# Split weights on one engine, feed-forward squares on ScalarE, and gates as a stacked fp32r pass

**Trace summary.** How to read it: one execution, slowest core, us unless ns; L and a number is a source line. 1 busy time by engine, 2 the same in 40 slices (tenths; PEclk the granted TensorE clock), 3 DMA queues, 4 the chain that set the end, 5 groups by cost and what they waited for, 6 DMA issues and landing times.

```text
span 3064.9 us, 43569 instructions
## 1 busy us (share of the span) xinstructions
PE 2908.5 (95%) x17565; PEld 2346.7 (77%) x17565; DVE 1817.9 (59%) x3092; ACT 1293.4 (42%) x2091; POOL 275.5 (9%) x148
## 2 busy tenths in 40 slices
PE   6999999999999999999999989999998998998998
PEld 4966554446777788785888758899997997987997
DVE  5457867653434777635587855698643555545554
ACT  3134321144443543325253155587554445334444
POOL 2000000000000000000000000000020442320442
PEclk7999999999999999999999999999999999989999
DMA  7312324323335222232223432455542663422662
GB/s 261 97 55 83 97 82 147 118 84 110 124 113 176 81 98 96 85 95 84 83 70 97 132 106 84 151 166 168 180 138 90 185 179 125 138 76 81 187 182 84
DMA packets 419626, 366.74 MB, mean 120 GB/s; under 512 B 20261, under 2 KB 392582, under 8 KB 419172
## 3 DMA queue, kind: packets, MB, share of 16 engines
q1 hardware_dynamic: 416928, 359.11, 38.0%
q0 software_dynamic: 1472, 4.47, 0.4%
q10 hardware_dynamic: 1028, 0.39, 0.1%
HBM read 360.80 MB, written 3.15 MB: 119 GB/s over the span
## 4 chain that ended last, share of the span: by engine, by line
PE 78%; DVE 10%; ACT 5%; issue 4%; DMA 2%; POOL 0%; SPq 0%; POOLq 0%; DVEq 0%; ACTq 0%
PE banks L921 7%; PE banks L1066 6%; PE banks L1068 6%; PE banks L1067 6%; PE banks L1194 5%; PE banks L935 4%; PE banks L937 4%; PE banks L936 4%; PE banks L1034 3%; PE banks L1460 3%; PE banks L1469 3%; ACT narrow_hi L1712 1%; PE banks L1335 1%; PE banks L1157 1%; PE banks L1158 1%
## 5 line engine op out<-in xcount | busy, mean ns | idle before, releaser
L2546 DVE TENSOR_TENSOR narrow_lo<-wring,narrow_hi 128x1024 fp32r<-128x1024 f32 (+1 forms) x212 | 269.0, 1271 | 375.1 <-ACT narrow_hi L1712 374.7
L1066 PE MATMUL banks<-operand_narrow,narrow_hi 128*128 128x256 f32 x1312 | 388.4, 296 | 22.1 <-POOL narrow_lo L891 9.3
L1712 ACT ACTIVATE narrow_hi<-wring 128x1024 fp32r<-128x1024 f32 (+2 forms) x312 | 309.0, 998 | 221.1 <-PE banks L1068 136.7
L891 POOL TENSOR_TENSOR narrow_lo<-wring,narrow_hi 128x1024 fp32r<-128x1024 f32 x100 | 251.5, 2518 | 1390.6 <-ACT narrow_hi L1712 1390.6
L1067 PE MATMUL banks<-operand_narrow,narrow_hi 128*128 128x256 f32 x1312 | 372.6, 284 | 0.0
L1068 PE MATMUL banks<-operand_narrow,narrow_lo 128*128 128x256 f32 x1312 | 372.6, 284 | 0.0
L1066 PEld LDWEIGHTS banks<-operand_narrow,narrow_hi 128*128 128x128 f32 x1312 | 251.6, 192 | 34.1 <-POOL narrow_lo L891 12.9
L1067 PEld LDWEIGHTS banks<-operand_narrow,narrow_hi 128*128 128x128 f32 x1312 | 251.9, 192 | 1.9 <-issue 0.2
L1068 PEld LDWEIGHTS banks<-operand_narrow,narrow_lo 128*128 128x128 f32 x1312 | 251.7, 192 | 0.0
L1460 PE MATMUL banks<-operand_a,wring 128*128 128x512 f32 (+1 forms) x512 | 174.2, 494 | 1.5 <-DVE conv_in L2808 1.5
L1066 PE MATMUL banks<-ff_h,narrow_hi 128*128 128x256 f32 x512 | 145.8, 285 | 2.6 <-DVE ff_h L3321 1.7
(11 more groups left out here) (500 smaller groups left out, 7014.6 us busy)
## 6 DMA issues: line engine op xcount, KB each, us to landing
wring<-in_w_in_dram SPq DMA_DIRECT2D x52, 1024.0 KB, 5.4
wring<-in_w_ada_dram SPq DMA_DIRECT2D x48, 1024.0 KB, 5.4
wring<-in_ffn_wup_dram SPq DMA_DIRECT2D x44, 1024.0 KB, 5.1
wring<-in_w_ff_in_dram SPq DMA_DIRECT2D x32, 1024.0 KB, 5.5
wring<-in_w_ff_out_dram SPq DMA_DIRECT2D x32, 1024.0 KB, 5.8
wring<-in_ffn_wdown_dram SPq DMA_DIRECT2D x32, 704.0 KB, 4.6
wring<-in_w_in_dram SPq DMA_DIRECT2D x36, 512.0 KB, 4.8
wring<-in_w_in_dil_dram SPq DMA_DIRECT2D x18, 1024.0 KB, 5.0
```

The source lines that it names most:

```text
L891: pool.tensor_tensor(NL[:, v % 4, 0:kn, :], w, NH[:, v % 4, 0:kn, :].bitcast(F32), ALU.subtract).then_inc(ev("narrow_lo_pool"), 1)
L1066: pe.matmul(out, wh, a[:, 0:SEQ], start=first, stop=False)
L1712: act.activation(dst, src, f, **kw).then_inc(*inc)
L2546: tt(NL[:, v % 4, 0:kn, :], w, NH[:, v % 4, 0:kn, :].bitcast(F32), ALU.subtract).then_inc(ev("narrow_lo"), 1)
```

**Starting point.**

- median of 3 runs: 3063.49 us (3062.54 to 3063.81)
- profiled execution: time, span: 3067.74 us, 3064.9 us
- TensorE matmul busy: 2908.5 us (95%), 17565 instructions
- VectorE busy: 1817.9 us (59%), 3092
- ScalarE busy: 1293.4 us (42%), 2091
- GpSimd busy: 275.5 us (9%), 148
- TensorE's share of the chain that ended last: 78%
- mean granted clock of TensorE: 0.978

**Task.**

```python
def reference(x, c, ctx, c_ctx, ...):
    x = first_block(x, c, ctx, c_ctx, ...)     # the trunk: two layers of gated linear attention, latent attention, convolution, gated FFN
    return second_block(x, p_2, positions_2, ...)
...
# first block, gates of the linear attention, pt = x @ w_in + b_in, cut in parts
    log_f = _heads(jax.nn.log_sigmoid((pt[4] @ p['gla_wa_f'] + p['gla_ba_f'])...) / GLA_TAU, GLA_HEADS)
    log_b = _heads(jax.nn.log_sigmoid((pt[5] @ p['gla_wa_b'] + p['gla_ba_b'])...) / GLA_TAU, GLA_HEADS)
...
# second block, layer i
        u = rms_norm(h, g_mix_pre[i])
        y = stick_breaking_attention(u, ...) if mixer == 0 else dilated_attention(u, ...)
        h = h + rms_norm(y, g_mix_post[i])
        u = rms_norm(h, g_ffn_pre[i])
        f = jnp.square(jax.nn.relu(u @ w_ff_in[i])) @ w_ff_out[i]
        h = h + rms_norm(f, g_ffn_post[i])
        gate = jax.nn.sigmoid(rms_norm(h, g_ple[i]) @ w_ple_gate[i])
        h = h + (p[i] @ w_ple[i]) * gate
```

**Change tried.** In the second block the low part of every weight is made on VectorE; GpSimd makes none. In the feed-forward there and in the last gate VectorE's turn at a weight comes one tile later than ScalarE's. The feed-forward's square is taken twice on ScalarE (once rounded to the high part, once in full) where VectorE squared and ScalarE copied. In the first block the gate ranks and gate weights are split, and high and low parts are stacked on 96 rows, so that one fp32r matmul per gate tile makes all three products. The weights' three copies are loaded by GpSimd's queue. In the first layer two key tiles come ahead of the gates. The backward running sum takes four VectorE instructions behind the scan in place of five, and more weights are split between gate tiles.

```diff
+    GW, _ = area(g_at, ("gate_w_parts", [P, 1024], F32R))
+    GRP, _ = area(td_at - 8192 - 64 - 2048, ("gate_rank_parts", [P, 512], F32R))
...
+    def z_splits(l):
+        return (1, 2, 4, 5, 6, 7) if l else (3, 4, 5, 6, 7)
...
-    def low_on_pool(v):
-
-        first = pl.narrow_first["sqk"]
-        return v >= first + 4 and v % 2 == 1
-
     def low_made(v):
-        return (ev("narrow_lo_pool") if low_on_pool(v) else ev("narrow_lo"),
-                sum(low_on_pool(i) == low_on_pool(v) for i in range(v + 1)))
+        return ev("narrow_lo"), v + 1
...
-        if l == 0:
-            pl.tiles(f"z{l}", 8)
-            cols_phase(f"k{l}", win, C_K, 512)
-        else:
-            pl.gemm(f"k{l}", [(cols_chunk(win, C_K), 2)], total=4)
-            pl.tiles(f"z{l}", 8)
-            pl.gemm(f"k{l}", [(cols_chunk(win, C_K + 256), 2)], lambda i: True, done=2)
+        pl.gemm(f"k{l}", [(cols_chunk(win, C_K), 2)], lambda i: l == 0, total=4)
+        pl.tiles(f"z{l}", 8)
+        pl.gemm(f"k{l}", [(cols_chunk(win, C_K + 256), 2)], lambda i: True, done=2)
...
+        def gate_weights(l):
+            pool.wait_ge(ev("zeroed"), l + 1)
+            for r in (0, 32, 64):
+                pool.dma_start(WA[r:r + 16, 0:512], a["gla_wa_f"][l]).then_inc(ev("gate_w_in"), 16)
+                pool.dma_start(WA[r + 16:r + 32, 512:1024], a["gla_wa_b"][l]).then_inc(ev("gate_w_in"), 16)
...
-        pool.memset(WA[0:32, :], 0.0).then_inc(ev("zeroed"), 1)
+        pool.memset(WA[0:96, :], 0.0).then_inc(ev("zeroed"), 1)
...
+        gate_weights(0)
...
         pool.wait_ge(*done(pl.last("down0")))
-        pool.memset(WA[0:32, :], 0.0).then_inc(ev("zeroed"), 1)
-        for v in range(len(pl.narrow)):
-            if low_on_pool(v):
-                _, w, kn = narrow_weights(v)
-                pool.wait_ge(ev("narrow_hi"), v + 1)
-                pool.tensor_tensor(NL[:, v % 4, 0:kn, :], w, NH[:, v % 4, 0:kn, :].bitcast(F32),
-                                   ALU.subtract).then_inc(ev("narrow_lo_pool"), 1)
+        pool.memset(WA[0:96, :], 0.0).then_inc(ev("zeroed"), 1)
+        gate_weights(1)
...
+            if l == 0:
+                for m in range(2):
+                    product3(F["k0"] + m, 0, key_halves, None if m else lambda k: pe.wait_ge(ev("keys_lo"), k + 1), 512)
             pe.wait_ge(*freed(F[f"gr{l}"]))
-            pe.wait_ge(ev("gate_w_in"), 32 * (l + 1))
+            pe.wait_ge(ev("gate_rank_hi"), 2 * (l + 1))
+            pe.wait_ge(ev("gate_w_lo"), l + 1)
             for m in range(8):
                 t = F[f"z{l}"] + m
                 start_tile(t)
-                pe.matmul(bank(t), WA[0:32, m * P:(m + 1) * P], GR[0:32, :],
+                pe.matmul(bank(t), GW[0:96, m * P:(m + 1) * P], GRP[0:96, :],
                           start=True, stop=True).then_inc(*made(t))
             pe.wait_ge(ev("keys_lo"), KD * (l + 1))
-            for m in range(2 * l, 4):
+            for m in range(2, 4):
                 product3(F[f"k{l}"] + m, l, key_halves, n=512)
...
-        def operand2(k, g, t, x_made, squared=0):
+        def operand2(k, g, t, x_made, first):
             act.wait_ge(*done(pl.last(a_before[k])))
             for m in range(KD):
                 x_made(m)
                 high(g, m)
-                if m >= squared:
-                    square(m)
+                square(m)
+            narrow(first, 4)
             deviation2(RS, t)
...
+            act.wait_ge(ev("gate_w_in"), 96 * (l + 1))
+            if l:
+                act.wait_ge(*done(pl.last("ln2_0")))
+            else:
+                act.wait_ge(*done(pl.last("xin")))
+            op(GW[0:96, :], WA[0:96, :], ACT.Copy, (ev("gate_w_hi"), 1))
             for m in range(KD):
                 act.wait_ge(ev("operand_a"), KD * 2 * l + m + 1)
                 op(KH[:, m, :], AF[:, m, :], ACT.Copy, (ev("keys_hi"), 1))
+            if l == 0:
+                split(n_split[0])
+                split(n_split[0])
+            t = F[f"gr{l}"]
+            act.wait_ge(*done(t))
+            for r in (0, 32):
+                op(GRP[r:r + 32, :], bank(t)[0:32, :], ACT.Identity, (ev("gate_rank_hi"), 1),
+                   bias=VEC[0:32, where[f"bgr{l}"]:where[f"bgr{l}"] + 1])
             split(n_split[0])
             split(n_split[0])
             log_table()
             for m in range(8):
-                if m == 4 or m == 6:
+                if m in z_splits(l):
...
-                    narrow(pl.narrow_first[f"ffin{l}.{h}"] + m, 4 if m < 2 else 3)
-                    act.wait_ge(ev("ff_full"), FT2 * l + 16 * h + m + 1)
+                    narrow(pl.narrow_first[f"ffin{l}.{h}"] + m, 4)
+                    act.wait_ge(*freed(F[f"ffin{l}.{h}"] + m))
                     if m == 0 and h:
                         act.wait_ge(pe_done["gemm"], pl.narrow_done[pl.narrow_first[f"ffout{l}.0"] + 15])
-                    op(HN[:, m, 0:SEQ], TD[:, 2 + m % 2, 0:SEQ], ACT.Copy, (ev("ff_hi"), 1))
+                    op(HN[:, m, 0:SEQ], TD[:, 2 + m % 2, 0:SEQ], ACT.Square, (ev("ff_hi"), 1))
+                    op(TD[:, 2 + m % 2, 0:SEQ], TD[:, 2 + m % 2, 0:SEQ], ACT.Square, (ev("ff_full"), 1))
...
                 n_narrow[0] += 1
-                if low_on_pool(v):
-                    continue
                 _, w, kn = narrow_weights(v)
                 dve.wait_ge(ev("narrow_hi"), v + 1)
                 tt(NL[:, v % 4, 0:kn, :], w, NH[:, v % 4, 0:kn, :].bitcast(F32), ALU.subtract).then_inc(ev("narrow_lo"), 1)
...
-                dve.wait_ge(ev("masks_in"), 16)
-                own(dve.tensor_copy(MK[:, :], TD.rearrange("p a n -> p (a n)")[:, 0:masks.shape[1]]))
-
+            def gate_weights():
+                dve.wait_ge(ev("gate_w_hi"), l + 1)
+                tt(GW[32:64, :], WA[32:64, :], GW[32:64, :].bitcast(F32), ALU.subtract).then_inc(ev("gate_w_lo"), 1)
+            if l:
+                gate_weights()
             for m in range(KD):
+                if l == 0 and m in (2, 5):
+                    lows(m // 5)
                 dve.wait_ge(ev("keys_hi"), KD * l + m + 1)
                 tt(KL[:, m, :], AF[:, m, :], KH[:, m, :].bitcast(F32), ALU.subtract).then_inc(ev("keys_lo"), 1)
             t = F[f"gr{l}"]
-            dve.wait_ge(*done(t))
-            ts(GR[0:32, :], bank(t)[0:32, :], VEC[0:32, where[f"bgr{l}"]:where[f"bgr{l}"] + 1], None,
-               ALU.add).then_inc(*free(t))
+            dve.wait_ge(ev("gate_rank_hi"), 2 * (l + 1))
+            stt(GRP[64:96, :], bank(t)[0:32, :], VEC[0:32, where[f"bgr{l}"]:where[f"bgr{l}"] + 1],
+                GRP[0:32, :].bitcast(F32), ALU.add, ALU.subtract).then_inc(*free(t))
+            if l == 0:
+                gate_weights()
+                lows(key_units(l) + 3)
             def keys(m0, m1):
...
                     t = F[f"k{l}"] + m
                     dve.wait_ge(*done(t))
...
+            if l == 0:
+                dve.wait_ge(ev("masks_in"), 16)
+                own(dve.tensor_copy(MK[:, :], TD.rearrange("p a n -> p (a n)")[:, 0:masks.shape[1]]))
             lows(key_units(l) + 1)
-            keys(0, 2 * l)
+            keys(0, 2)
...
+                    own(dve.tensor_copy(TD[:, 1, 0:2], cum.rearrange("p (s n) -> p s n", n=SEQ)[:, :, SEQ - 1]))
                     own(tt(TD[:, 0, :], TD[:, 0, :], TA[:, m % 2, :], ALU.subtract))
-                    own(dve.tensor_copy(TD[:, 1, 0:2], cum.rearrange("p (s n) -> p s n", n=SEQ)[:, :, SEQ - 1]))
-                    own(tt(cum, TD[:, 0, :], cum, ALU.subtract))
-                    own(ts(cum[:, 0:SEQ], cum[:, 0:SEQ], TD[:, 1, 0:1], None, ALU.add))
-                    ts(cum[:, SEQ:512], cum[:, SEQ:512], TD[:, 1, 1:2], None, ALU.add).then_inc(*free(t))
+                    own(stt(cum[:, 0:SEQ], TD[:, 0, 0:SEQ], TD[:, 1, 0:1], cum[:, 0:SEQ], ALU.add, ALU.subtract))
+                    stt(cum[:, SEQ:512], TD[:, 0, SEQ:512], TD[:, 1, 1:2], cum[:, SEQ:512], ALU.add,
+                        ALU.subtract).then_inc(*free(t))
                     dve.wait_ge(*freed(t))
-                if m == 4 or m == 6:
+                if m in z_splits(l):
                     lows(n_low[0])
             dve.wait_ge(*freed(F[f"z{l}"] + 7))
-            keys(2 * l, 4)
+            keys(2, 4)
...
                 def low_half(m):
                     dve.wait_ge(ev("ff_hi"), FT2 * l + 16 * h + m + 1)
+                    dve.wait_ge(ev("ff_full"), FT2 * l + 16 * h + m + 1)
                     tt(HN[:, m, SEQ:512], TD[:, 2 + m % 2, 0:SEQ], HN[:, m, 0:SEQ].bitcast(F32),
                        ALU.subtract).then_inc(ev("ff_h"), 1)
                 for m in range(16):
                     t = F[f"ffin{l}.{h}"] + m
                     x = TD[:, 2 + m % 2, 0:SEQ]
-                    narrow(pl.narrow_first[f"ffin{l}.{h}"] + m, 4 if m < 2 else 3)
+                    narrow(pl.narrow_first[f"ffin{l}.{h}"] + m, 3 if m else 4)
...
                     stt(x, bank(t, 0, SEQ), 0.0, RS, ALU.max, ALU.mult).then_inc(*free(t))
```

(21 more changed lines are left out.)

**Forecast.** The prediction took TensorE to bound the kernel at all three places the change touches. Its terms summed as 3063 - 11 - 3 - 8, about 3041 us, with a range of 3028 to 3054 us.

**After the run.** The edit saved 1.2% of the run time.

| | before | after |
|---|---|---|
| median | 3063.65 us (3062.54 to 3065.74, 4 runs) | 3028.63 us (3023.74 to 3031.61, 4 runs) |
| ratio | | 0.9879, 95% interval 0.9861 to 0.9897 |
| profiled span | 3064.9 us | 3029.3 us |

What follows compares the result with a forecast made beforehand.

Steps and rivals of the forecast that it cites:

- -11 us for the first trunk layer's gates: First gate stage: one fp32r pass saves about 10 us, denser TensorE work 2 to 3 more, some given back: -11 us.
- -3 us for the second's: Second trunk layer: gates take 2 to 4 us instead of 9.47; half counted because TensorE already waits for others: -3 us.
- -8 us for the second block: Second block: TensorE's 9.3 us of waits for GpSimd's low parts go, some return as waits for VectorE: -8 us.
- waits that come back as waits for VectorE: Second block: some of TensorE's 9.3 us of removed GpSimd waits return for VectorE, leaving -8 us.
- The strongest way to slower: Second block: VectorE falls behind TensorE, 100 moved low parts cost 0.3 us each; +30 against -14, about 3080 us; slower 0.03.
- VectorE's room: Second block: a TensorE tile of 2.9 us leaves VectorE room for one low part of 1.27 us.
- ScalarE's squares: Second block's feed-forward: VectorE loses 64 squares, which helps it take over 100 low parts; no separate size given.
- gate products in one fp32r pass: First layer: eight instructions at 0.30 us, 2.4 us in all, replace sixteen taking 12.73 us; about 10 us go.
- a clock kept up by two key tiles: First layer: two key products ahead of the gates fill the wait for gate ranks, worth 2 to 3 us more.
- the weights' low part: First gate stage: VectorE, busy 9.34 of 10 us, takes this on too, so some of the saving is given back.
- ScalarE's two weights: Second layer: ScalarE splits two weights after the gate ranks, not before; partly why only half was counted, -3 us.

**Why the prediction was right in direction and too small.**

The prediction was 3041 us as the sum of three terms: -11 us for the first trunk layer's gates, -3 us for the second's, -8 us for the second block. Measured were 3028.63 us, and by the traces of before and after -8.6, 0 and -26 us.

**The main cause** of the 35 us is the second block, where two parts of the change give most of it only together: all low parts on VectorE, and the order that lets VectorE take a weight one tile behind ScalarE. By the traces, from its first values to its last products, that block took 801.2 us before and 775.3 us after. All low parts on VectorE in the old order made it 851.4 us (the kernel 3114.06 us); the changed kernel with the old order put back took 837.9 us there (3093.67 us). The new order alone, with the low parts left on GpSimd and the squares on VectorE, took 794.2 us (3051.35 us), and with all low parts on VectorE in addition 775.8 us (3028.84 us).

**The term that failed is the second block's, -8 us for -26 us.** It was priced by the 9.3 us that TensorE's group shows as waits for GpSimd, with a part taken off for waits that come back as waits for VectorE. In the stretch of 801.2 us TensorE's waits for GpSimd were 10.2 us, and all of them left. But none came back: TensorE's other idle time fell too, by 7.4 us, mostly waits for VectorE, and its busy time by 8.3 us for the same matmuls, at a mean granted clock of 0.98 in place of 0.97. The prediction had no term for these 15.7 us. Behind them stand two costs that no wait for GpSimd shows:

- *GpSimd held VectorE up.* With 100 GpSimd subtractions added to the change that nobody waits for, the kernel took 3068.21 us, 40 us more. In its trace VectorE's low half of a hidden tile, an instruction of 0.42 us with two operands in SBUF, takes up to 2.64 us while a subtraction runs. The trace of the kernel before shows it as well, in the rotations of the second layer:

```profile
2627.19 2.93 POOL L891 TENSOR_TENSOR narrow_lo<-wring,narrow_hi 128x1024 fp32r<-128x1024 f32 x1 [2.33 <-ACT narrow_hi L1712]
2627.79 0.42 DVE L2636 TENSOR_TENSOR tmp_dve<-banks,b_sin 128x256 f32<-128x256 f32 x1
2628.12 2.29 DVE L2637 TENSOR_TENSOR b_qk<-b_qk,b_cos 128x256 f32<-128x256 f32 x1
```

  GpSimd's low part runs from 2627.19 to 2630.12. The VectorE instruction that reads PSUM (`banks`) takes 0.42 us in the middle of it; the next, with two operands in SBUF, takes 2.29 us and ends just behind GpSimd's. The largest share of such time lay in VectorE's own low parts of 128x1024 (some 29 us for 92 of them), 1536 ns on the mean before and 1224 ns after in the stretches of 801.2 and 775.3 us:

```profile
L2546 DVE TENSOR_TENSOR narrow_lo<-wring,narrow_hi 128x1024 fp32r<-128x1024 f32 x92 | 141.3, 1536 | 266.2 <-ACT narrow_hi L1712 266.2
```

```profile
L2561 DVE TENSOR_TENSOR narrow_lo<-wring,narrow_hi 128x1024 fp32r<-128x1024 f32 x185 | 225.5, 1224 | 227.8 <-ACT narrow_hi L1713 226.9
```

  Such time is counted as VectorE's busy time, and TensorE's waits that follow are put down to VectorE: with the new order alone 8.0 us are for VectorE's `ff_h` and 1.3 us for GpSimd, and yet taking GpSimd's low parts away then gave 18.4 us of the block (794.2 to 775.8).
- *A round trip between ScalarE and VectorE.* When VectorE waits in each round for the high part of that round, and ScalarE for the eviction behind the low part, a tile takes 3.64 us against TensorE's 2.9 us. This was measured with the changed kernel in the old order, all low parts on VectorE: TensorE's tiles in the first feed-forward start 3.64 us apart, and 2.88 us in the change. With half of them on GpSimd VectorE skips every second of these waits, by the code, so the kernel before should have paid less; the new order alone is worth 7 us there (801.2 to 794.2).

**The strongest way to slower was real.** The prediction named it: VectorE falls behind with low parts and evictions in one order, +30 us against 14 us saved. The low parts alone on VectorE, in the old order, did that and cost 50 us in the block (801.2 to 851.4). What the prediction passed over is that the new order (VectorE's later turn, and ScalarE's next weight ahead of the row scale) takes that round of waits away: it counted VectorE's room by its work in a tile (a low part of 1.27 us in 2.9 us), and the order not at all.

**ScalarE's squares**, which the prediction counted as relief for VectorE, are worth nothing in the change: with the squares put back alone it took 3028.84 us. Where GpSimd makes half of the low parts, in the new order, they are worth 10.5 us of the second block (794.2 to 783.7): there VectorE's square, with both operands in SBUF, took 1.26 us on the mean of 64 against 0.42 us undisturbed. In the kernel before, in the old order, GpSimd did not meet it (0.42 us on the mean).

**The first trunk layer was right.** The forecast took 10 us for gate products in one fp32r pass and 2 to 3 us for a clock kept up by two key tiles ahead of them, and gave some back for VectorE. In the pair of traces it gave 8.6 us for the 11 forecast, and on the mean of nine traces, with the old and the new trunk, some 11 us (its products with `gla_kt`, behind the values, begin at 167.2 and 156.4 us). The timeline of TensorE after shows the eight gates in 2.03 us, forecast as 2.4, and what was given back:

```profile
63.74 2.03 PE L1418 MATMUL banks<-gate_rank_parts,gate_w_parts 96*128 96x512 f32 x8
68.64 0.61 PE L932 MATMUL banks<-keys_a_hi,weights_hi_more 128*128 128x512 f32 x1 [2.87 <-DVE gla_cf L2751]
```

The granted clock was 1.00 from 52 to 65 us, as the two key tiles and the gates followed each other, where it had been 0.57 before with TensorE busy for 12.62 of the 13 us, nearly all on the gates over 32 rows. No run separates the stacked pass from the two key tiles. Then the third key tile waits 2.87 us for the bank of the first gate, which VectorE's running sum frees, and the clock falls to 0.83 on the mean from 65 to 75 us. So VectorE gave it back by its running sum, and not, as the prediction had it, by the weights' low part.

**The second layer gave nothing, for -3 us.** The gate products fell from 9.47 us to 2.7 us, but they were no longer what the next step waits for. Before, ScalarE waited 8.77 us for TensorE's first gate, and began its log-sigmoid 21.9 us behind the layer's first products. After, it came to the gate late by its own work (rank parts, two weights to split, a table load) and began 23.9 us behind them. From there to the layer's last `gla_kt` product it takes 102.8 us before and 102.4 us after: what TensorE saved became waits, the longest of 7.6 us for a value weight's low part, which VectorE makes behind its gate work. The prediction named ScalarE's two weights and still counted half of the saving. With 6.2 us of idle matmuls ahead of the gates the log-sigmoid began 27.9 us behind the first products, and the value products 3.5 us later than in the change; the kernel took 3030.08 us, where a difference of 1.5 us is within the spread of the runs. So this path had some 2 to 3 us of slack for TensorE, and that is why shorter gates gave nothing; no run moved ScalarE's work out of the way.

**What to carry to other kernels.**

Before a weight's preparation is shared between VectorE and GpSimd, look for VectorE groups whose longest instruction is far above the median, and count that time as GpSimd's cost; the wait that names GpSimd is only a part of it (here 10.2 of 26 us, and 1.3 of 18.4 us once the order had changed). Where two engines that run in order hand a piece to each other in each tile, add up the round of waits and compare it with the tile of the engine that should set the pace; another order of the turns can be worth more than any instruction moved (here 63 us of the block, 837.9 to 775.3). Count a saving on one engine only where the next step on the path waits for that engine, and not beyond the point where another comes later.

**What was not expected of the hardware.**

In these traces a GpSimd subtraction and a VectorE instruction with two SBUF operands do not run side by side: the one that comes second ends behind the first, 2.63 us in place of 0.42 us for VectorE. With 100 idle GpSimd subtractions added to the change, one that started just behind a VectorE low part took 3.38 us, where the mean of the 100 is 2.93 us. The Trainium skill has the rule ("SBUF — State Buffer", section "Who interferes with whom"): a VectorE instruction with two SBUF inputs contends with a GpSimd instruction that reads SBUF, one blocks fully, and the order of issue decides which. The traces here agree, also in that the instruction which reads PSUM keeps its 0.42 us.

That 100 such subtractions with no reader cost 40 us of a kernel whose TensorE is busy for 95% of the span, and that GpSimd's low parts cost 50 us when VectorE made them in the old order, shows how little a busy share says of slack: VectorE is busy for only about 60% of the span. How the gain of the order splits between the later turn and the earlier weight ahead of the row scale was not tried.
